# Who moves the blocks of the attention's exchange across partition quarters

**Trace summary.** How to read it: one execution, slowest core, us unless ns; L and a number is a source line. 1 busy time by engine, 2 the same in 40 slices (tenths; PEclk the granted TensorE clock), 3 DMA queues, 4 the chain that set the end, 5 groups by cost and what they waited for, 6 DMA issues and landing times.

```text
span 2404.4 us, 30025 instructions
## 1 busy us (share of the span) xinstructions
PE 2282.0 (95%) x12052; PEld 1488.4 (62%) x12052; DVE 785.3 (33%) x1444; ACT 514.0 (21%) x1050; POOL 490.9 (20%) x685
## 2 busy tenths in 40 slices
PE   6999999999997999999989999899999959999996
PEld 4545555655444888788755455455654447887884
DVE  2401155553328211121143022555623552211213
ACT  2310032222334110001142001222323320110012
POOL 3000023342001332232210000243310022322321
PEclk9999999999998999999999999999999979999998
DMA  9100066875455898899950002754342268998888
GB/s 340 36 0 22 19 176 162 168 159 132 149 188 212 265 285 284 281 287 292 324 181 18 22 1 88 165 125 106 93 123 97 87 217 282 287 292 279 281 289 301
DMA packets 205114, 427.61 MB, mean 178 GB/s; under 512 B 29312, under 2 KB 64312, under 8 KB 205024
## 3 DMA queue, kind: packets, MB, share of 16 engines
q1 hardware_dynamic: 162336, 352.28, 44.8%
q0 software_dynamic: 24832, 55.61, 10.1%
q10 hardware_dynamic: 17856, 18.49, 3.3%
HBM read 339.34 MB, written 47.65 MB: 161 GB/s over the span
## 4 chain that ended last, share of the span: by engine, by line
PE 88%; DMA 4%; DVE 3%; SPq 3%; issue 1%; ACT 1%; ACTq 0%; POOL 0%; DVEq 0%; POOLq 0%
PE PS L1430 11%; PE PS L1268 11%; PE PS L1437 11%; PE PS L1459 9%; PE PS L1049 9%; PE PS L1200 7%; PE PS L1142 6%; PE PS L1003 6%; PE PS L990 4%; PE PS L1154 3%; PE PS L1453 2%; PE PS L1103 1%; DMA r<-r 1%; DMA ring<-in_w_down_dram 1%; PE PS L1288 1%
## 5 line engine op out<-in xcount | busy, mean ns | idle before, releaser
L1430 PEld LDWEIGHTS PS<-r,ring 128*128 128x128 f32 x2048 | 285.8, 192 | 25.9 <-issue 24.0
L1430 PE MATMUL PS<-r,ring 128*128 128x160 f32 x2048 | 288.1, 302 | 10.8 <-ACT r L1751 9.6
L1268 PE MATMUL PS<-ring,mix 128*128 128x512 f32 x640 | 287.8, 597 | 0.0
L1437 PE MATMUL PS<-r,ring 128*128 128x160 f32 x2048 | 283.4, 299 | 0.0
L1437 PEld LDWEIGHTS PS<-r,ring 128*128 128x128 f32 x2048 | 279.9, 190 | 0.0
L1459 PE MATMUL PS<-ring,r 128*128 128x512 f32 x496 | 221.2, 599 | 0.0
L1049 PE MATMUL PS<-r,ring 128*128 128x512 f32 (+1 forms) x576 | 208.4, 521 | 1.6 <-ACT r L1551 1.6
L1268 PEld LDWEIGHTS PS<-ring,mix 128*128 128x128 f32 x640 | 116.9, 190 | 128.1 <-issue 127.9
L1142 PE MATMUL PS<-lat,r 128*128 128x512 f32 (+1 forms) x416 | 188.6, 588 | 4.0 <-ACT r L1594 2.7
L1200 PE MATMUL PS<-r 128*128 128x256 f32 x768 | 176.2, 387 | 13.6 <-issue 13.6
L1200 PEld LDWEIGHTS PS<-r 128*128 128x128 f32 x768 | 148.8, 194 | 49.2 <-issue 29.5
(11 more groups left out here) (309 smaller groups left out, 2343.2 us busy)
## 6 DMA issues: line engine op xcount, KB each, us to landing
ring<-in_w_gate_dram SPq DMA_DIRECT2D x32, 2048.0 KB
ring<-in_w_up_dram SPq DMA_DIRECT2D x32, 2048.0 KB
ring<-in_w_down_dram SPq DMA_DIRECT2D x31, 2048.0 KB
ring<-in_w_ada_dram SPq DMA_DIRECT2D x15, 2048.0 KB, 11.3
r<-ring SPq DMA_DIRECT2D x108, 96.0 KB
x_dram<-r SPq DMA_DIRECT2D x20, 512.0 KB, 2.9
r<-x_dram SPq DMA_DIRECT2D x20, 512.0 KB, 4.5
r<-r SPq DMA_DIRECT2D x96, 96.0 KB
```

The lines of the kernel that those rows point to most:

```text
L1268: ins = pe.matmul(psum(2 * (s % 2) + n, 512), mix[:, k, tile * P:(tile + 1) * P], W_OUT[n][:, k, :], start=(k == 4), stop=(k == 3))
L1430: ins = pe.matmul(PS[:, b // 2, (b % 2) * 256:(b % 2) * 256 + SLOTS], W_G[:, k, b * P:(b + 1) * P], XST[par][:, k, :], start=(k == 0), sto ...
L1437: ins = pe.matmul(PS[:, 2 + b // 2, (b % 2) * 256:(b % 2) * 256 + SLOTS], W_U[:, k, b * P:(b + 1) * P], XST[par][:, k, :], start=(k == 0), ...
```

**Old kernel.**

| what | value |
|---|---|
| time, median of 3 | 2403.8 us (2402.75 to 2405.05) |
| profiled execution | 2406.11 us, span 2404.4 us |
| TensorE matmul busy | 2282.0 us, 95% of the span |
| VectorE busy | 785.3 us, 33% |
| ScalarE busy | 514.0 us, 21% |
| GpSimd busy | 490.9 us, 20% |
| mean granted TensorE clock | 0.978 |
| TensorE's share of the chain that ended last | 88% |

**Reference program.**

```python
def one_block(qi):
    s = jnp.einsum('bqhd,bkhd->bhqk', qi, k).astype(jnp.float32) * scale
    p = jax.nn.softmax(s, axis=-1).astype(v.dtype)
    return jnp.einsum('bhqk,bkhd->bqhd', p, v)
...
mod_lat = (jax.nn.silu(c) @ w_ada[l] + b_ada[l])[:, None, :]
```

**Patch.** ScalarE no longer issues any DMA of the exchange. VectorE copies the six blocks whose target is quarter 2 or 3, right after it has inverted the sums and ahead of the bias addition. SP keeps the six for quarters 0 and 1, in the last item too. VectorE's copies count up `pt_kept`, the semaphore that counted GpSimd's copies only, now ten per item. To keep that count in order, VectorE and GpSimd each wait, ahead of their copies of item n, until all ten of item n-1 are counted.

```diff
--- before.py
+++ after.py
@@ -43,6 +43,7 @@
 
 
 PROMPT_TILES = None
+MOVES = 10
 ITEMS = [(_p, PROMPT_TILES) for _p in range(2)]
 for _p in range(2):
     ITEMS += [(_p, t) for t in range(PT, NT)]
@@ -569,7 +570,7 @@
                     load_ada_bias(i)
                 for n in range(NI):
                     i = chunk_at(l, n)
-                    exchange(n, (0, 1) if n < NI - 1 else range(4))
+                    exchange(n, (0, 1))
                     if i >= 0:
                         load_ada_weights(i + 2)
                         load_ada_bias(i + 2)
@@ -592,8 +593,8 @@
                         sp.wait_ge(xo_ready, at(l, NT, t - 1))
                     sp.dma_start(XD[t % 2], x_tile(l, OUT_ORDER[t])).then_inc(xd_landed[t % 2], 16)
 
-                sp.wait_ge(pt_landed[0], at(l, 192 * NI // 2, 192 * NI // 2))
-                sp.wait_ge(pt_kept, at(l, 4 * NI, 4 * (NI - 1)))
+                sp.wait_ge(pt_landed[0], at(l, 96 * NI // 2, 96 * NI // 2))
+                sp.wait_ge(pt_kept, at(l, MOVES * NI, MOVES * (NI - 1)))
                 load_xd(0)
                 load_xd(1)
                 for t in range(NT):
@@ -750,6 +751,8 @@
                     groups, x = groups_of(n)
                     if n == 0:
                         pool.wait_ge(ada_zeroed, l + 2)
+                    else:
+                        pool.wait_ge(pt_kept, at(l, MOVES * NI, MOVES * n))
                     pool.wait_ge(p_turned, at(l, 2 * NI, 2 * n + 2))
                     if n >= 2:
                         pool.wait_ge(o_summed, at(l, NI, n - 1))
@@ -790,7 +793,7 @@
                                    mod_dram[l, 0:1, 5 * D + 256 * j:5 * D + 256 * (j + 1)].to_broadcast([32, 256]))\
                         .then_inc(g_landed, 16)
                 keep_diagonal(NI - 1)
-                pool.wait_ge(pt_kept, at(l, 4 * NI, 4 * NI))
+                pool.wait_ge(pt_kept, at(l, MOVES * NI, MOVES * NI))
                 spread_inverses(NI - 1)
 
                 pool.wait_ge(ptab_ready, at(l, 1, 1))
@@ -1182,8 +1185,8 @@
                         return
                     p, t = ITEMS[n]
                     if chunks[0] == 0:
-                        pe.wait_ge(pt_landed[n % 2], at(l, 192 * NI // 2, 192 * (n // 2 + 1)))
-                        pe.wait_ge(pt_kept, at(l, 4 * NI, 4 * (n + 1)))
+                        pe.wait_ge(pt_landed[n % 2], at(l, 96 * NI // 2, 96 * (n // 2 + 1)))
+                        pe.wait_ge(pt_kept, at(l, MOVES * NI, MOVES * (n + 1)))
                         if n:
                             pe.wait_ge(o_copied, at(l, NI, n))
                     if t is PROMPT_TILES:
@@ -1606,8 +1609,8 @@
                     p, t = ITEMS[n]
                     act.wait_ge(max_ready, at(l, 2 * NI, 2 * n + slot + 1))
                     if n >= 2:
-                        act.wait_ge(pt_landed[n % 2], at(l, 192 * NI // 2, 192 * (n // 2)))
-                        act.wait_ge(pt_kept, at(l, 4 * NI, 4 * (n - 1)))
+                        act.wait_ge(pt_landed[n % 2], at(l, 96 * NI // 2, 96 * (n // 2)))
+                        act.wait_ge(pt_kept, at(l, MOVES * NI, MOVES * (n - 1)))
                     if t is PROMPT_TILES:
                         for i in range(PT):
                             c = 2 * slot + i
@@ -1639,25 +1642,10 @@
                     act.wait_ge(uvh_summed, at(l, NU, m + 1))
                     act.activation(mix[:, h, t0:t0 + 512], psum(bank, 512), ACT.Copy).then_inc(uvh_copied[0], 1)
 
-                def exchange(n, quarters):
-
-                    groups, x = groups_of(n)
-                    act.wait_ge(p_turned, at(l, 2 * NI, 2 * n + 2))
-                    if n >= 2:
-                        act.wait_ge(o_summed, at(l, NI, n - 1))
-                    for a in quarters:
-                        for b in [b for b in range(4) if b != a]:
-                            dst = turned(n)[32 * a:32 * a + 32, 0:4 * groups * x].rearrange("p (g x) -> p g x", g=groups)
-                            src = Pr[n % 2][32 * b:32 * b + 32, 0:4 * groups * x].rearrange("p (g x) -> p g x", g=groups)
-                            act.dma_start(dst[:, :, x * b:x * (b + 1)], src[:, :, x * a:x * (a + 1)])\
-                                .then_inc(pt_landed[n % 2], 16)
-
                 for n in range(NI):
                     exponents(n, 0)
                     exponents(n, 1)
                     copy_out(n - 2)
-                    if n < NI - 1:
-                        exchange(n, (2, 3))
                 for m in range(6):
                     copy_value_heads(m)
                 copy_out(NI - 2)
@@ -1982,6 +1970,20 @@
                     rows = Pr[n % 2][:, w * slot:w * (slot + 1)]
                     dve.transpose(rows, rows).then_inc(p_turned, 1)
 
+                def move_blocks(n, quarters):
+
+                    groups, x = groups_of(n)
+                    dve.wait_ge(p_turned, at(l, 2 * NI, 2 * n + 2))
+                    if n:
+                        dve.wait_ge(pt_kept, at(l, MOVES * NI, MOVES * n))
+                    if n >= 2:
+                        dve.wait_ge(o_summed, at(l, NI, n - 1))
+                    for a in quarters:
+                        for b in [b for b in range(4) if b != a]:
+                            dst = turned(n)[32 * a:32 * a + 32, 0:4 * groups * x].rearrange("p (g x) -> p g x", g=groups)
+                            src = Pr[n % 2][32 * b:32 * b + 32, 0:4 * groups * x].rearrange("p (g x) -> p g x", g=groups)
+                            dve.tensor_copy(dst[:, :, x * b:x * (b + 1)], src[:, :, x * a:x * (a + 1)]).then_inc(pt_kept, 1)
+
                 def invert_sums(n):
 
                     m = 4 if ITEMS[n][1] is PROMPT_TILES else 2
@@ -2045,6 +2047,7 @@
                     turn_blocks(n, 1)
                     divide_out(n - 4)
                     invert_sums(n)
+                    move_blocks(n, (2, 3))
                     bias_modulation(chunk_at(l, n))
                 divide_out(NI - 4)
                 copy_value_heads(6)
```

**Effect.** Change in run time: +0.63%.

| | kernel before | kernel after |
|---|---|---|
| median | 2404.43 us (2402.75 to 2406.31) | 2419.66 us (2416.72 to 2422.89) |
| span of the profiled execution | 2404.4 us | 2415.0 us |

The ratio is 1.0063, with a 95% interval of 1.0046 to 1.0081: the change made the kernel 0.6% slower, some 15 us. The two profiled executions lie 10.6 us apart, as the one of the kernel after was the fastest of its four, and that is the difference the traces can explain.

The account below looks back on a forecast made before the run. TensorE was taken to bound the kernel in attention's steady stretch. Losses of 9 us in the first layer and 6 in the second, about 16 us with small change, gave 2420 us, range 2402 to 2448 us.

Parts of the forecast that it names:

- small change: Whole kernel: the unitemised remainder that takes the layers' 9 plus 6 us to about 16 us.
- TensorE bounds attention, and ScalarE's DMAs were not on its path: Attention's steady stretch: TensorE's matmuls follow without a gap, so the six DMAs ScalarE gives up save nothing by themselves.
- Six copies are 3.4 us: VectorE, each item: six 32x768 copies at about 0.57 us, 3.4 us, less than its 4.7 us idle between plain items.
- The new wait for GpSimd's copies matters more than the copies: VectorE's copies wait for late GpSimd's copies of the item before, delaying bias and TensorE's transpose; some 9 and 6 us lost.
- 9 us in the first layer, at item 3's transpose: First layer: transpose moves from 361.2 to about 374.1, 12.9 us later; 3.5 us was already a gap, some 9 lost.
- 6 us in the second layer, at item 5: Second layer: transpose moves from 1579.9 to about 1589.0, 9 us later, less about 3 us of gaps that followed.
- The way to a faster kernel, a much shorter round trip through DRAM: Inverse's round trip: GpSimd no longer lags, gaps of 3.5 and some 10 us vanish, about 2392 us; chance of faster 0.13.

**Why the total came out right and its parts only in part.**

Attention goes through items, one tile of queries each; some items also carry a chunk of the modulation, to which VectorE adds a bias and which TensorE then transposes. GpSimd copies four blocks of each item and then waits until the item's inverse sums are stored in DRAM. The mutual wait is this: VectorE and GpSimd each wait, ahead of their copies of an item, until all ten copies of the item before are counted.

The cause of the slower time: VectorE now waits for GpSimd and copies six blocks right between its own transposes of an item and the two things that TensorE needs from VectorE next, the bias addition and the next row maxima. TensorE waited 24.0 us for the bias where the kernel before had 13.6 us of gaps ahead of its value matmuls, and the spans differ by 10.6 us; on a second chip it was 22.8 against 9.5 us, and 13.1 us. With the copies moved behind the bias and the mutual wait of VectorE and GpSimd taken out, the ratio to the kernel before fell from 1.0057 (1.0037 to 1.0076) to 1.0023 (1.0012 to 1.0035) on one chip, 2417.0 to 2409.7 us.

That the total came near the forecast (15 us slower, 16 foretold as 9 plus 6 and about 1 of small change) was in part luck. Net of the gaps that went, TensorE's waits grew by 9.7 us in the first layer and 0.7 us in the second, on the second chip by 8.5 and 4.8 us, and they were made up otherwise than foretold.

- *TensorE bounds attention, and ScalarE's DMAs were not on its path.* Right for TensorE, which is busy for 2282.0 us before and 2284.4 us after. That the issues that went save nothing is not shown, as no run took them out alone.
- *Six copies are 3.4 us.* Right where VectorE copies alone: 3.47 us. While GpSimd copied too, six took 5.55 us, which the prediction did not have.
- *The new wait for GpSimd's copies matters more than the copies.* This step failed for the bias. The wait alone, put into the kernel before, made TensorE wait 29.9 us for the bias and cost nothing (ratio 0.9988, 0.9968 to 1.0007, on a chip where GpSimd is later than elsewhere): what TensorE loses there it does not lose again ahead of the value matmuls. Taking the mutual wait out of the changed kernel brought 1.0057 to 1.0044, with intervals that overlap. At item 3 the copies then ran beside GpSimd's, and from the inverted sums to the bias it took 5.75 us, against 5.26 us with the wait. The wait is not free everywhere, though: with the bias put first, the ratio was 1.0062 (1.0039 to 1.0085) with the mutual wait and 1.0023 (1.0012 to 1.0035) without it, if on two chips. There the wait stops VectorE ahead of the next row maxima, which the prediction did not look at.
- *9 us in the first layer, at item 3's transpose.* Right for the layer, half the size at that place. It ran at 372.7 where 374.1 was foretold, but TensorE waited 8.3 us and not 12.9, and less the gap of 3.5 us that went, that is 4.7 us. TensorE reached the transpose 3.3 us later than before (364.5 and 361.2), most of it lost at item 0 already, and the prediction had taken its arrival as unchanged. GpSimd's copies of item 2 also ended 1.6 us earlier (368.8 and 370.4), 0.9 us of it because attention began earlier. The layer's 9.7 us are these 4.7, the 2.7 us of item 0 (below) and 2.3 us at items 1, 5, 11 and 13.
- *6 us in the second layer, at item 5.* The wrong place and size: item 5's transpose waited 0.2 us. TensorE waited at item 3, 8.0 us, where a gap of 6.8 us had stood before, and later gaps of 0.6 and 2.7 us went. So the layer lost 0.7 us in waits, and its attention took 277.6 us where it had taken 277.5. By the prediction's own working item 3 would have waited 16.2 us (GpSimd's copies of item 2 ended at 1555.2, plus 3.7 us, against a transpose at 1542.7). It waited half of that: counted from the start of attention, TensorE came 3.8 us later, and GpSimd's copies ended 4.7 us earlier.
- *Left out altogether:* item 0. There VectorE does not wait for GpSimd, and 2.4 us of copies stand in front of the bias (1.9 us at item 1; at item 0 GpSimd copied at the same time). TensorE waited 2.7 us in each layer, where it had no wait before, and its next matmuls in the first layer ran slower, the rotary ones 2.08 us and not 1.13. So 24.0 us are 5.4 (item 0), 16.2 (item 3) and 2.4 us (the rest), and less 13.6 us they make the 10.4 us. The foretold 16 us was a sum of terms too large and terms not seen.
- *The way to a faster kernel, a much shorter round trip through DRAM.* On average it shortened by 0.3 us per item (309.6 to 299.5 us over 36), too little to end GpSimd's lateness. But at item 1, which decides when item 3's transpose can run, it shortened in both layers on both chips: 10.45 to 8.93 and 12.56 to 6.88 us, 10.02 to 7.55 and 9.96 to 7.01 us. So the foretold counter-effect was at work, and it is a reason why item 3's waits were 8 us and not 13 or 16. (Without its two gaps, 3.5 and 10.1 us, the time would be 2390 us and not the 2392 given.)

What is not settled: with the copies behind the bias and no mutual wait, 6.3 us stay. In its trace the gaps ahead of the value matmuls are 16.0 us, 6.5 us more than in the kernel before, and GpSimd's copies 13.4 us longer. That the slowed copies make GpSimd later, and so TensorE, fits both numbers, but no run removed the slowing alone. Nor do the runs give the bias's place and the mutual wait separate shares: either change alone gained little or nothing, and only both together are clear of the noise. With the bias first and the mutual wait kept, on the chip with the longer round trips, the ratio was 1.0062; TensorE then waited 12.9 us for the next exponentials and 14.2 us ahead of the value matmuls.

**What to carry to other kernels.**

Work given to an engine with much idle time is free only if nothing that the busiest engine waits for stands behind it in that engine's queue: look at what comes next, and not at the share of busy time. A wait for an engine that is late anyway may cost nothing, because its lateness was going to be paid a few microseconds later; a kernel with only the wait showed it, on the chip where that engine was latest. Such a wait should then stand where nothing else is behind it. And before copies are split over VectorE and GpSimd, the price of each should be taken with the other copying too.

**What the runs showed of the hardware that I had not expected.**

**VectorE and GpSimd slow each other's SBUF copies.** Six copies of 32x768 took 3.48 us alone and 5.55 us beside GpSimd's four, those 3.45 and 4.32 us. The Trainium skill, page "SBUF — State Buffer", section "Who interferes with whom", says that a VectorE copy in a two-port mode and a GpSimd instruction take a shared pair of SBUF ports in turn, each for its whole duration. No row shows the mode; the trace agrees that both are held up. But one after the other they would need 3.48 and 3.45, that is 6.93 us, and both were done within 5.55 us, so the hold did not cover the whole of each row's duration here.

**After a wait TensorE ran at half its clock.** In the kernel after, TensorE idled 8.26 us ahead of item 3's transpose; the granted clock was 1.00 before and 0.50 after, that is 2.4 and then 1.2 GHz, and the twelve rotary matmuls took 4.90 us, later in the same trace 2.85 us. The windows are 360.0 to 364.4, 364.4 to 372.6 and 372.6 to 376.0 us; the columns are the stretch, its length, the busy times of TensorE, its weight loads, VectorE, ScalarE and GpSimd, the granted clock, DMA share and GB/s:

```profile
360.00:364.40 4.40, 4.40 (x70) 2.48 (x60) 4.35 (x4) 3.11 (x5) 0.00 (x0) 1.00 0.00 2
364.40:372.60 8.20, 0.07 (x1) 0.00 (x0) 3.85 (x9) 0.00 (x0) 4.62 (x6) 0.66 0.79 184
372.60:376.00 3.40, 3.27 (x9) 1.51 (x11) 0.30 (x3) 0.00 (x0) 0.00 (x0) 0.50 1.25 200
```

```profile
373.13 4.90 PE L1157 MATMUL PS<-lat,r 64*128 64x512 f32 x12
...
388.49 2.85 PE L1157 MATMUL PS<-lat,r 64*128 64x512 f32 x12
```

The kernel before paid this too, behind its gap of 3.52 us: the granted clock was 0.50 from 370.4 to 373.0 us, and 24 value matmuls took 7.01 us there and mostly 5.34 us elsewhere.

**The same kernel differed by 1.2% between chips**, 2431.1 and 2403.4 us. The round trip through DRAM on which this change turns was longer in the trace taken on the slower one of the kernel before with one wait added: GpSimd idled 340.5 us over 36 items, against 309.6 us on the faster one.
